# A new order of modulations, weight sums, gates and decays in a two-layer float32 block kernel

**Profiler page.** How to read it: one execution, slowest core, us unless ns; L and a number is a source line. 1 busy time by engine, 2 the same in 40 slices (tenths; PEclk the granted TensorE clock), 3 DMA queues, 4 the chain that set the end, 5 groups by cost and what they waited for, 6 DMA issues and landing times.

```text
span 2182.3 us, 26495 instructions
## 1 busy us (share of the span) xinstructions
PE 2013.6 (92%) x10460; PEld 1153.2 (53%) x10460; DVE 760.4 (35%) x1671; ACT 405.9 (19%) x864; POOL 94.7 (4%) x92
## 2 busy tenths in 40 slices
PE   5999998897999999999798799999999899998999
PEld 3577885643334334333475533333333776677887
DVE  3366548334110110111547211111111598711411
ACT  2013322212111110111216211111111232421101
POOL 0000006000000000001000100000000000000000
PEclk8999999997999999999899899999999999898999
DMA  9731249123999999999830599999999723333240
GB/s 360 267 116 39 105 173 396 68 84 120 410 413 364 407 415 401 406 406 402 300 116 31 199 411 427 429 405 430 427 427 420 272 97 100 104 120 131 77 155 20
DMA packets 114668, 570.29 MB, mean 261 GB/s; under 512 B 6288, under 2 KB 20880, under 8 KB 89984
## 3 DMA queue, kind: packets, MB, share of 16 engines
q1 hardware_dynamic: 105440, 537.71, 62.0%
q0 software_dynamic: 6688, 25.65, 3.2%
q10 hardware_dynamic: 2432, 5.38, 0.6%
HBM read 560.20 MB, written 8.52 MB: 261 GB/s over the span
## 4 chain that ended last, share of the span: by engine, by line
PE 68%; DMA 9%; DVE 7%; issue 2%; ACT 2%; ACTq 0%; POOL 0%; DVEq 0%; PEldq 0%; POOLq 0%; SPq 0%
PE banks L604 17%; PE banks L1083 8%; PE banks L1020 6%; DMA weight_ring<-in_moe_w_down 5%; PE banks L1193 5%; PE banks L696 3%; PE banks L824 3%; PE banks L1060 3%; PE banks L1478 3%; DVE pages L2062 2%; PE banks L1147 2%; PE banks L1037 2%; PE banks L618 2%; DMA pages<-h_rows,pages 2%; PE banks L1111 1%
## 5 line engine op out<-in xcount | busy, mean ns | idle before, releaser
L604 PE MATMUL banks<-pages,weight_ring 128*128 128x256 f32 (+1 forms) x1664 | 378.7, 389 | 4.5 <-ACT pages L1730 1.6
L604 PEld LDWEIGHTS banks<-pages,weight_ring 128*128 128x128 f32 x1664 | 319.0, 193 | 65.0 <-issue 20.9
L2062 DVE TENSOR_TENSOR pages<-banks,pages 128x512 f32<-128x512 f32 (+3 forms) x231 | 137.8, 630 | 457.4 <-PE banks L990 178.2
L1083 PE MATMUL banks<-weight_ring,pages 128*64 128x512 f32 x964 | 217.4, 597 | 4.7 <-DMA weight_ring<-in_moe_w_gate 2.0
L1833 ACT ACTIVATE pages<-banks 128x512 f32<-128x512 f32 (+1 forms) x147 | 82.6, 572 | 680.5 <-PE banks L1020 138.6
L1020 PE MATMUL banks<-weight_ring,pages 128*64 128x512 f32 x896 | 199.7, 598 | 8.1 <-DMA weight_ring<-in_moe_w_up 4.0
L2062 DVE TENSOR_TENSOR pages<-pages 128x512 f32<-128x512 f32 (+11 forms) x268 | 167.6, 645 | 18.0 <-PE banks L838 6.7
L2062 DVE TENSOR_TENSOR pages<-pages,banks 128x512 f32<-128x512 f32 (+1 forms) x41 | 28.2, 688 | 398.3 <-PE banks L1083 175.5
L1083 PEld LDWEIGHTS banks<-weight_ring,pages 128*64 128x64 f32 x964 | 67.4, 138 | 147.9 <-issue 133.1
L1020 PEld LDWEIGHTS banks<-weight_ring,pages 128*64 128x64 f32 x896 | 63.5, 138 | 136.7 <-issue 129.8
L1705 ACT ACTIVATE pages<-banks 128x256 f32<-128x256 f32 (+2 forms) x172 | 67.9, 419 | 346.4 <-PE banks L604 221.2
(11 more groups left out here) (334 smaller groups left out, 2158.7 us busy)
## 6 DMA issues: line engine op xcount, KB each, us to landing
weight_ring<-in_moe_w_down SPq DMA_DIRECT2D x64, 2048.0 KB, 17.8
weight_ring<-in_moe_w_gate SPq DMA_DIRECT2D x62, 2048.0 KB, 16.7
weight_ring<-in_moe_w_up SPq DMA_DIRECT2D x62, 2048.0 KB, 17.5
weight_ring<-in_ada_w SPq DMA_DIRECT2D x24, 2048.0 KB, 16.6
weight_ring<-in_even_w_in SPq DMA_DIRECT2D x18, 2048.0 KB, 19.7
weight_ring<-in_odd_w_in SPq DMA_DIRECT2D x8, 2048.0 KB, 8.6
weight_ring<-in_odd_w_out SPq DMA_DIRECT2D x6, 2048.0 KB, 9.0
weight_ring<-in_odd_w_qkv SPq DMA_DIRECT2D x3, 2048.0 KB, 13.1
```

What stands on the lines that cost most here:

```text
L604: last = pe.matmul(b[:, 0:w], s[:, k, m * P:(m + 1) * P], src(k)[:, t0:t0 + w], start=(k == 0), stop=(k == nk - 1))
L1083: last = pe.matmul(to, xg[:, par, k, 64 * half:64 * half + 64], rows, start=(half == 0 and k == 0), stop=(half == 1 and k == 3))
L2062: return dve.tensor_tensor(out_, a, b, op)
```

**Starting point.**

| what | value |
|---|---|
| time, median of 3 | 2182.09 us (2181.01 to 2186.01) |
| profiled execution, time / span | 2184.09 us / 2182.3 us |
| TensorE matmul (PE) busy | 2013.6 us, 92% |
| TensorE weight load (PEld) busy | 1153.2 us, 53% |
| VectorE (DVE) busy | 760.4 us, 35% |
| ScalarE (ACT) busy | 405.9 us, 19% |
| GpSimd (POOL) busy | 94.7 us, 4% |
| mean granted clock of TensorE | 0.962 |
| HBM traffic | 261 GB/s over the span |

**Reference program.**

```python
def hgrn2_mixer(p, pc, lb, onorm_g):          # q, ff, fb, i, g = chunks 0..4 of the input projection
    q = heads(jax.nn.silu(q.astype(F32)) * (A_DK ** -0.5))
    def gates(f_raw, lb_d):
        f = lb_d + (1.0 - lb_d) * jax.nn.sigmoid(f_raw.astype(F32))
        return 1.0 - f, jnp.log(f)
    # both directions: a decayed linear recurrence over context, then over the latents
    ...

def even_layer_mixer(h, hc, w_in, w_out, ...):
    p, pc = h @ w_in, hc @ w_in                # 1024 x 4096: 8 chunks of 512 columns
    ya, yac = hgrn2_mixer(...)                 # chunks 0..4
    yb, ybc = diff_attention_mixer(...)        # chunks 5..7: q and k (with rope), v
    return jnp.concatenate([ya, yb], -1) @ w_out, ...

for layer in range(DEPTH):
    mod = (jax.nn.silu(c) @ ada_w[layer] + ada_b[layer])      # 1024 x 6144: 12 chunks; the same for c_ctx
    h = rms_norm(x, norm_mix_g[layer]) * (1.0 + sc1) + sh1    # hc likewise
    y, yc = mixer(h, hc)
    x = x + g1 * y                                            # xc likewise
    h2 = rms_norm(x, norm_ffn_g[layer]) * (1.0 + sc2) + sh2
    x = x + g2 * routed_moe(h2, ...)                          # 16 experts, 2 for each token
```

**Change tried.** Nothing is computed otherwise; instructions change places. Beside chunk 6 the four modulation chunks follow products 3 to 6 of the seven instead of 1 to 4. The weight sums of chunk 3 are made after four evacuations of chunk 7 instead of before them, and those of chunk 4 are spread over four rounds of the attention loop (the two temporaries of chunks 3 and 4, and of 0 and 1, swap places). In the last two chunks the gates of heads 2 and 3 are made before the evacuation of M3, and those of heads 0 and 1 after it. Ahead of the recurrence the cycle of banks is counted anew and one modulation product is put in front of the first step; the two decay products are made by head group, and each group is released by itself. In the mixture of experts the token ids are taken before the rest rows are added.

```diff
--- before.py
+++ after.py
@@ -281,7 +281,7 @@
 
     def temps(c):
 
-        n, at = {6: (6, 0), 3: (7, 0), 4: (7, 1024), 0: (7, 0), 1: (7, 1024), 2: (8, 0)}.get(c, (12, 512))
+        n, at = {6: (6, 0), 3: (7, 1024), 4: (7, 0), 0: (7, 1024), 1: (7, 0), 2: (8, 0)}.get(c, (12, 512))
         return [pages(n, 512, at + 512 * v).rearrange("p (a t) -> p a t", a=2) for v in range(2)]
 
     def quad(c, row, col):
@@ -700,11 +700,11 @@
 
         columns_sum("norm_m1", pages(4, 4096).rearrange("p (k t) -> p k t", k=KT), KT, NTOK)
         h = lambda k: H[:, k]
-        for c, first in ((5, 4), (6, 8)):
+        for c, first, skip in ((5, 4, 0), (6, 8, 2)):
             for n in range(7):
                 in1_product(c, n)
-                if n < 4:
-                    ada_main(0, first + n)
+                if skip <= n < skip + 4:
+                    ada_main(0, first + n - skip)
         ada_fold(1, 8)
         in_banks(*range(8))
         pe.wait_ge(sem("rope_loaded"), ROPES_LOADED["rope1"])
@@ -792,6 +792,8 @@
                     last = pe.matmul(b[:, hd * P:(hd + 1) * P], kk[:, hd, c * P:(c + 1) * P],
                                      q1[:, hd, c * P:(c + 1) * P], start=(n == 0), stop=(n == 1))
             close_job(job, last)
+        in_banks(*range(7))
+        ada_main(1, 3)
         for step, (n, g) in enumerate(STEPS):
             L = LEVELS[n]
             pe.wait_ge(sem(f"hgrn_q{g}"), n + 1)
@@ -806,8 +808,8 @@
                     last = pe.matmul(to, k_mixed[:, step % 3, at:at + P], halves(Q_PAGES[1], Q_PAGES[0], 1024 * g + at, P, L),
                                      start=True, stop=True)
                 close_job(job, last)
-            if step < 9:
-                ada_main(1, step + 3)
+            if step < 8:
+                ada_main(1, step + 4)
             if step == 11:
                 ada_fold(2, 12)
         in_banks(0, 1, 2, 3)
@@ -2243,10 +2245,9 @@
         for half, src in ((0, qB), (1, kB)):
             for pair in range(2):
                 rope(("rope1", half, pair), src[:, 2 * pair:2 * pair + 2, 0:NX], cos1, sin1, rope_tmp, "rope_done")
-        weight_sums(3)
         for product in ("M6", "M2", "M7", "M5"):
             in1_out(7, product)
-        weight_sums(4)
+        weight_sums(3)
         for product in ("M4", "M3"):
             in1_out(7, product)
 
@@ -2277,6 +2278,8 @@
                 c, product = (3, 4, 0)[i // 7], PRODUCTS[0][i % 7]
                 if product != "M1":
                     in1_out(c, product)
+                if 1 <= i < 5:
+                    weight_sums(4, (i - 1,))
                 if 8 <= i < 12:
                     weight_sums(0, (i - 8,))
 
@@ -2315,9 +2318,10 @@
                 in1_out(1 + d, product)
             if d == 0:
                 weight_sums(2)
-            for product in ("M4", "M3"):
-                in1_out(1 + d, product)
+            in1_out(1 + d, "M4")
             for m in (2, 3, 0, 1):
+                if m == 0:
+                    in1_out(1 + d, "M3")
                 dve.wait_ge(sem("in1_sigmoid"), 4 + 4 * d + (3 if m >= 2 else 4))
                 c = 4 * d + m
                 link(dve.tensor_scalar(f[:, m], f[:, m], rest[:, c:c + 1], lower[:, c:c + 1], ALU.mult, ALU.add))
@@ -2331,12 +2335,11 @@
                 .then_inc(taken_sem(job), 1)
         wait_taken(dve, ("hd", 3))
         dve.wait_ge(sem("masks_loaded"), 16)
-        tt(pages(9), pages(4), pages(5), ALU.mult).then_inc(sem("hgrn_decayed_q"), 1)
-        dve.wait_ge(sem("hgrn_decayed_q"), 1)
-        tt(pages(4), pages(4), pages(6), ALU.mult).then_inc(sem("hgrn_decayed_q"), 1)
-        dve.wait_ge(sem("hgrn_decayed_q"), 2)
         for g in range(2):
-            dve.sem_inc(sem(f"hgrn_q{g}"), 1)
+            first, q, past, ahead = (pages(n, 1024, 1024 * g) for n in (9, 4, 5, 6))
+            tt(first, q, past, ALU.mult).then_inc(sem("hgrn_decayed_q"), 1)
+            dve.wait_ge(sem("hgrn_decayed_q"), g + 1)
+            tt(q, q, ahead, ALU.mult).then_inc(sem(f"hgrn_q{g}"), 1)
 
         def double_group(g, h):
 
@@ -2609,10 +2612,10 @@
                     col = dve.value_load(expert_at[0:1, bass.ds(e + 1, 1)], min_val=0, max_val=N_EXP)
                 dve.wait_ge(*moe_filled(l, "ids" if l == 0 else "spread", g))
                 select_slots(g + 1, col)
+                if l == 0:
+                    token_ids(g + 1)
                 if rest is not None:
                     add_rest(it - 1, rest)
-                if l == 0:
-                    token_ids(g + 1)
                 if narrow and not final:
                     dve.wait_ge(*moe_filled(l, "up1", wide_it))
                     dve.sem_inc(moe_taken(l, "up1", 0)[0], 1)
```

**Effect.** The kernel now needs 0.59% less time.

The changed kernel takes 2169.64 us (median of 5, 2166.65 to 2170.9) against 2182.05 us (median of 5, 2181.01 to 2186.01): 12.4 us less. The ratio is 0.9941, 95% interval 0.993 to 0.9952, that is 10.5 to 15.3 us. The profiled execution of the changed kernel took 2166.65 us with a span of 2164.8 us; it is the fastest of its five and the profiled one before is 2 us above its median, so the two traces differ by 17.5 us, 5 us more than the medians. Stages are therefore compared as lengths, and over more than one trace where there are more.

What follows compares the result with a forecast made beforehand. TensorE, busy for 2013.6 of 2182.3 us, was taken to bound the kernel, so only closed gaps and low-clock matmuls behind them count: -3.3 - 3.9 + 1.7 - 4 - 2.5 - 2 = -14 us, giving 2168 us, range 2160 to 2176.

Steps and rivals of the forecast that it cites:

- the recurrence: Ahead of the recurrence's first step: TensorE's 5.49 us idle gap partly closes, but VectorE's chain soon bounds; -4 us.
- chunk 6: First layer: two input products cover the 4.57 us modulation weight wait; about half returns at the fold; -3.3 us.
- chunk 7: First layer: weight sums move behind four evacuations, ending a 2.33 us bank wait and a slow product; -3.9 us.
- The mixture: MoE of layer 0: token ids no longer behind the rest rows; gathered-row waits 5.2 us, weight stream near limit; -2 us.
- The last masked copy's bank: Recurrence's end: the projection's first half waits for an earlier bank and runs inside the 6.56 us wait; -2.5 us.
- The gates: Last two chunks: two gates ahead of chunk 2's last evacuation lengthen the 0.87 us wait for the modulations' bank; +1.7 us.
- The reverse case of the forecast: M3's evacuation and spread sums cost 1.2 us in ten attention rounds, recurrence stays VectorE-paced; about 2188 us; slower: chance 0.03.

**Why the prediction was right, and which of its sizes were wrong.**

With the instructions in the new order the kernel takes 2169.6 us instead of 2182.1 us; 2168 us were forecast, from a sum of six parts. **The main cause is that gaps of TensorE, which is busy 92% of the time, closed in two places.** In the first mixture of experts the gathers are issued earlier: that part alone, in the kernel before, saved 5.5 us (ratio 0.9975, 0.9963 to 0.9986). In the first layer the order closes gaps before and around the recurrence: all the rest without that part saved 7.9 us (0.9964, 0.9952 to 0.9976). Together 13.4 us, and the whole measured 12.9 us by its ratio. The total came out near the forecast by luck: the recurrence and chunk 6 were forecast 2.6 and 2.5 us too high, chunk 7 perhaps too, and against them stood a loss of 1.7 us that never came and a mixture forecast 3.5 us too low.

**The mixture was forecast at 2 us and is worth 5.5 us.** The forecast counted only the 5.2 us of waits for gathered rows and took more than half of even these away, on the ground that the weight stream, the transfers that bring the experts' weights, is near its limit. The second expert shows the mechanism. Before:

```profile
559.59 0.38 PE L935 MATMUL banks<-small,pages 128*128 128x1 f32 x2
...
564.75 1.37 DVE L2062 TENSOR_TENSOR pages<-banks,pages 32x512 f32<-32x512 f32 x2 [13.60 <-ACT pages L1885]
566.16 0.16 DVE L2566 CAST pages<-banks 128x1 uint32<-128x1 f32 x1
...
567.19 0.91 POOL L1614 DMA_INDIRECT pages<-h_rows,pages  x1 [33.50 <-DVEq L2568]
...
578.20 1.98 PE L943 MATMUL banks<-small,pages 128*128 128x128 f32 x8 [4.34 <-DMA pages<-h_rows,pages]
```

After:

```profile
552.19 0.38 PE L937 MATMUL banks<-small,pages 128*128 128x1 f32 x2
...
552.61 0.16 DVE L2569 CAST pages<-banks 128x1 uint32<-128x1 f32 x1 [8.85 <-PE banks L937]
553.64 0.91 POOL L1616 DMA_INDIRECT pages<-h_rows,pages  x1 [27.35 <-DVEq L2571]
...
557.38 1.37 DVE L2064 TENSOR_TENSOR pages<-banks,pages 32x512 f32<-32x512 f32 x2 [4.62 <-ACT pages L1887]
...
566.38 1.24 PE L945 MATMUL banks<-small,pages 128*128 128x128 f32 x8
```

The ids stand in their bank 0.4 us after the first row's start in both. Before, VectorE, in order, stood at the rest rows until ScalarE had copied them, and cast the ids 6.6 us after that start; after, 0.4 us. The rows landed 11.0 us after the gather's issue before (567.19 to 578.20), when TensorE had run out of other matmuls for 4.34 us. From the id matmul to the transposes it is 18.6 us before and 14.2 us after, 4.4 us less, and the eight transposes take 1.98 us before (lower clock behind the gap) and 1.24 us after. The 32 matmuls of the next product, 3 us further on, take 8.36 us before and 7.09 us after, so the low clock behind the one gap costs another 2 us, which the forecast put at nothing. The mixture as a whole takes 529.8 and 527.1 us in the two traces with the ids behind the rest rows, and 520.9 to 524.9 us in the six with the ids in front. So the weight stream did not take the gain back. Two experiments leave the cause no rival: with only the ids moved in the kernel before, the waits for gathered rows behind the first expert's are gone and 5.5 us are saved; with only the ids moved back in the changed kernel, a wait of 4.09 us returns at the second expert.

**The last masked copy's bank was sized rightly.** Forecast: 2.5 us, since the output projection's first half would run inside the wait instead of behind it. Before, the end of the recurrence was:

```profile
391.47 1.32 DVE L2384 COPY_PREDICATED pages<-pages,banks 128x512 f32<-128x512 uint32 x2
...
392.93 5.19 PE L824 MATMUL banks<-pages,weight_ring 128*128 128x512 f32 x8 [6.56 <-DVE pages L2384]
...
397.96 3.73 PE L838 MATMUL banks<-pages 128*128 128x128 f32 x32
```

After:

```profile
384.91 5.37 PE L826 MATMUL banks<-pages,weight_ring 128*128 128x512 f32 x8 [3.52 <-DVE pages L2387]
...
386.50 1.32 DVE L2387 COPY_PREDICATED pages<-pages,banks 128x512 f32<-128x512 uint32 x2
...
390.12 3.73 PE L840 MATMUL banks<-pages 128*128 128x128 f32 x32
```

The next matmuls behind that half, the side scores (397.96 and 390.12), start 5.2 us after the last masked copy's end before and 2.3 us after, 2.9 us less; in the changed kernel without the new count of the banks they start 5.9 us after it. In all five traces with the new count it is 0.6 to 2.3 us; the 0.6 us is the one trace in which the half ran at full clock (3.67 us).

**The recurrence was forecast to gain 4 us from its earlier start and gained 1.4 us.** The forecast had that VectorE's chain would soon bound, but still took 4 of the 5.49 us of TensorE's gap as gain. The first step itself starts only 2.2 us earlier (10.7 us behind the start of the diagonal scores, which are made ahead of the recurrence, instead of 12.9 us): 1.45 us of the gap stayed, and 1.9 us of it went to the modulation product that was put there and only changed its place. From the diagonal scores to the end of the last masked copy it is 72.8 us before and 71.4 us after. 1.1 us of that is the decays by head group: with them undone alone, the first step starts 2.2 us later and the copy ends 1.1 us later. The rest of the earlier start was lost at VectorE, which sets the pace from there on. The timeline after, two steps:

```profile
334.85 2.86 POOL L1599 TENSOR_TENSOR pages<-pages 128x1024 f32<-128x1024 f32 x1 [1.53 <-PE banks L808]
335.60 4.53 DVE L2064 TENSOR_TENSOR pages<-pages 128x1024 f32<-128x1024 f32 x2
...
338.96 3.87 POOL L1599 TENSOR_TENSOR pages<-pages 128x1024 f32<-128x1024 f32 x1 [1.25 <-DVE pages L2064]
340.04 1.40 DVE L2387 COPY_PREDICATED pages<-pages,banks 128x512 f32<-128x512 uint32 x2
...
341.33 3.93 DVE L2064 TENSOR_TENSOR pages<-pages 128x1024 f32<-128x1024 f32 x2
...
345.17 1.39 DVE L2387 COPY_PREDICATED pages<-pages,banks 128x512 f32<-128x512 uint32 x2
```

Two such products take 2.36 us where GpSimd is idle, and 4.53 or 3.93 us here. GpSimd ends at 337.71 us and VectorE at 340.13 us, 2.42 us later; GpSimd ends at 342.83 us and VectorE at 345.26 us, 2.43 us later. That is as if both products had run only after GpSimd's. One by one, the first of each pair takes 3.19 and 2.60 us, the second 1.23 us. GpSimd is held in turn: its product at 338.96 starts while VectorE's second runs until 340.13, and takes 3.87 us instead of 2.86 us. So the two engines take turns, a step costs about 2.86 + 2.36 = 5.2 us, and the masked copies stand 5.13 us apart (340.04 to 345.17). In this stretch VectorE waited 3.8 us for GpSimd's results in the kernel before and not at all after; part of that waiting came back as longer products. The Trainium skill, "SBUF — State Buffer", section "SBUF: two separate sides", says that the pair of ports that VectorE and GpSimd share is an exclusive lock for a whole instruction, also for VectorE operations with two SBUF inputs. By that rule the products should follow one another, and these rows agree.

**The gates were forecast to cost 1.7 us and cost nothing.** The wait behind them is 0.93 us, 0.87 us before. VectorE has the evacuation of M4 at 306.80 us and the gates from 308.19 us, while TensorE needs until 310.2 us for M3 (3.6 us a product); the four gate operations take 2.0 us and fit. The forecast set the gates against the evacuation of M3 and not against the product M3, which is still running then. Nor does a gain of the gates' new place show: the decay products start 8.2 us behind the start of the diagonal scores both before and after.

**Chunk 6 was forecast at 3.3 us and shows about 0.8 us.** The forecast let half of the gain come back as a wait at the fold. The wait did move there, but more of it: 4.8 to 5.2 us in the five traces of the new order against 1.47 us in the old, so 3.3 us or more of the 4.57 us. And the clock behind that longer wait was left out: the eight rope matmuls take 5.17 to 6.60 us then, and 3.70 us in the old order, which eats another 1.5 to 2.9 us. From chunk 6's first product to chunk 7's first it is 44.0 to 44.9 us in three traces of the old order and 42.8 to 44.3 us in five of the new; the ranges overlap, so a gain is likely but not shown.

**Chunk 7 was forecast at 3.9 us; in the traces it is worth 1.5 to 4.1 us, by what stands around it.** From chunk 7's first product to the attention it is 28.4 us before and 24.3 us after, so in this pair the forecast fits. But 1.5 us of that is the fourth product at the lower clock (5.22 us), which the kernel before with only the token ids moved, so with the same order here, has at full clock (3.69 us, stretch 26.8 us), and with the sums put back in front in the changed kernel the stretch is 25.7 us and the time 2169.68 us, no loss beyond the spread. The wait there is 1.21 instead of 2.33 us, because TensorE comes later from its slow rope matmuls: counted from their start, chunk 7's first product starts at 5.6 instead of 3.5 us, the sums at 11.8 instead of 10.9 us. The parts of chunks 6 and 7 thus overlap and are not to be added, as the forecast did.

The reverse case of the forecast, that work spread over the attention loop would hold TensorE up in each round, did not happen: from the first attention scores to the diagonal scores it is 167.6 us before and after. Nor does its own sum give the 2188 us it named: ten rounds of 1.2 us and the 4 us of the recurrence on top of 2168 us make 2184 us.

What stays open: the single parts of 1 to 3 us in the first layer rest on traces alone, since the times of one kernel spread over more than that. The gates and the modulation product ahead of the first step were not undone alone.

**What to carry to other kernels.**

Look at what an in-order engine waits for just ahead of a small instruction that starts a long transfer: moving a 0.16 us cast in front of 1.4 us of work, and of the wait for it, brought 5.5 us (3.1 to 8.1). When a gap of the bounding engine is closed, name the engine that sets the pace next and add its work up as it runs beside its neighbours, not alone: here 5.49 us of gap gave a start 2.2 us earlier and 1.4 us at the end. And price a moved wait together with the matmuls at low clock behind it: a gap that moves from one place to another keeps that price, and two parts that close neighbouring gaps are not worth the sum of both.

**What the hardware showed that was not expected.**

A 128x1024 product of two SBUF pages takes 1.2 us on VectorE while GpSimd is idle. Begun 0.75 us or 2.4 us after a GpSimd product, it ends 1.1 us after GpSimd's end both times (335.60 to 338.79, with GpSimd until 337.71; 341.33 to 343.93, with GpSimd until 342.83). The masked copies, which have PSUM as one input, run beside GpSimd at 0.7 us each (1.40 us for two at 340.04).

The low clock is not tied to a place in the program. The same 64 small matmuls of the first norm, ahead of any changed instruction, take 1.95 us in the trace before and 3.62 us in the one after; eight rope matmuls behind the same wait of about 5 us take 5.17, 5.77, 5.99, 6.53 and 6.60 us in five traces. From 40 to 60 us, ahead of any changed instruction, the mean granted clock is 0.91 before and 0.81 after, a mean over time spent at the two levels of 2.4 and 1.2 GHz. The Trainium skill, "TensorE: Matmul & The Clock Gate", section "Part 1: The HAM clock gate", says that the number of matmuls at the cold clock varies from run to run for one and the same kernel; these traces agree. A single trace is thus no price for a clock dip.
